# Reordering the head of the first projection and the recurrent gates' turns in a decoder layer on eight cores

### What is the reference?

```python
mod = (c @ w_mod + b_mod)                       # 6 vectors of 1024
sh1, sc1, g1, sh2, sc2, g2 = split(mod, 6)
h = rms_norm(x, norm_mix) * (1 + sc1) + sh1
u = h @ w_in                                    # conv 1024, q 512, k/v 6 x 128, gates 24, lru x 512, lru gate 512
# recurrent branch, 8 heads of 64:
xr = causal_depthwise_conv(u_lx, w_conv)        # width 4
r = sigmoid(xh @ w_a + b_a);  i = sigmoid(xh @ w_x + b_x)
log_a = -8 * r * softplus(-lam);  a = exp(log_a)
bterm = sqrt(-expm1(2 * log_a)) * (i * xr)
h_t = a_t * h_(t-1) + bterm_t                   # scan over the positions
y_lru = (h * gelu(u_lg)) @ w_o
# conv branch: a * sigmoid(g), width-31 depthwise conv, layer norm, silu, @ w_o
# attention branch: compressed, selected and windowed keys and values
merged = sum_b sigmoid(h @ w_merge + b)_b * y_b
x += g1 * (merged @ w_out);  x += g2 * SwiGLU(rms_norm(x) ...);  out = rms_norm(x, final_norm)
```

### What does the change do?

- **First stage.** The last turned tile (7) is copied by ScalarE, after the high half of lx0, and no longer by VectorE. TensorE's slice 0, first 512 positions, is taken term by term over the four channel groups: wh·HH first, waiting for HH and the high half only, then wl·HH, then wh·HL. Slice 1 is modulated and lowered in halves, and TensorE waits for each half of it.
- **Second stage, ScalarE.** root(1) moves from before kw's copy to behind the turn gates(2,0). root(2) moves from before gates(3,0) to behind gates(3,0) and `keep_v(1)`; `keep_v(1)` so comes ahead of `hidden(1)`.
- **Second stage, TensorE.** gates(2,1) goes ahead of the conv pair g0/g1. vw's turned values go ahead of `compress_in(1)`. `compress_out(1)` goes behind the pair g2/g3.

```diff
-        TURNED_BY_ACT, TURNED_BY_DVE = (1, 3, 5, 6), (0, 2, 4, 7)
+        TURNED_BY_ACT, TURNED_BY_DVE = (1, 3, 5, 6, 7), (0, 2, 4)
 # ScalarE
             turned_x(6)
             hi("lx0")
+            turned_x(7)
...
-                modulate(k, slice(0, S), 2)
+                if k == 1:
+                    modulate(k, positions(0), 1)
+                    modulate(k, positions(1), 1)
+                else:
+                    modulate(k, slice(0, S), 2)
...
             hidden(0)
-            lru_root(1)
             put_window(KALL[:, S:], unit_used("kw"), "kw_out")
             act.wait_ge(s["cout_mm"], 1)
             act.activation(KC[:, 0:NCMP], PS[:, 1, P:P + NCMP], ACT.Copy).then_inc(s["kvc_ready"], 1)
             lru_gates(2, 0)
+            lru_root(1)
             put_window(VWT[:], unit_used("vw"), "vw_out")
             lru_gates(2, 1)
             lru_decay(2)
             keep_v(0)
             gate_sigmoid(0)
+            lru_gates(3, 0)
+            keep_v(1)
             lru_root(2)
-            lru_gates(3, 0)
             hidden(1)
-            keep_v(1)
             lru_gates(3, 1)
 # TensorE
+            pe.wait_ge(s["xt_out_act"], TURNED_BY_ACT.index(6) + 1)
+            wh, wl = halves("lx0", 2)
+            for n, (w, h) in enumerate(((wh, HH), (wl, HH), (wh, HL))):
+                if n == 0:
+                    pe.wait_ge(s["w_hi"], SPLIT.index(AT["lx0"]) + 1)
+                    pe.wait_ge(s["h_hi"], 1)
+                elif n == 1:
+                    wait_unit(pe, "lx0")
+                else:
+                    pe.wait_ge(s["h_lo"], 1)
+                for c in range(CC):
+                    pe.matmul(PS[:, c, :], w[:, 0, c * P:(c + 1) * P], h[:, 0, positions(0)], start=(n == 0), stop=False)
             pe.wait_ge(s["xt_out_act"], len(TURNED_BY_ACT))
+            pe.wait_ge(s["xt_out_dve"], len(TURNED_BY_DVE))
...
-                    if k == 0 and half:
-                        pe.wait_ge(s["xt_out_dve"], len(TURNED_BY_DVE))
-                    pe.wait_ge(s["h_lo"], half + 1 if k == 0 else 2 * k + 2)
+                    if k == 0 and half == 0:
+                        continue
+                    pe.wait_ge(s["h_lo"], 2 * k + half + 1 if k < 2 else 2 * k + 2)
...
+            lru_gates(2, 1)
             conv_pair("g", 0, 0)
-            lru_gates(2, 1)
...
             lru_gates(3, 0)
-            compress_in(1)
             pe.wait_ge(s["vt_out"], 1)
             for k in range(KW // P):
                 last = pe.transpose(...)
             last.then_inc(s["vt_mm"], 1)
+            compress_in(1)
             lru_gates(3, 1)
-            compress_out(1)
             pe.wait_ge(s["vt_out"], 2)
             conv_pair("g", 1, 5)
+            compress_out(1)
             conv_pair("a", 1, 4)
 # VectorE
             h_low(0, positions(0), 1, 1)
-            turned_x(NB - 1)
             mod0_dot(2)
             h_low(0, positions(1), 2, 1)
...
-                h_low(k, slice(0, S), 2 * k + 2, 2)
+                if k == 1:
+                    h_low(k, positions(0), 3, 1)
+                    h_low(k, positions(1), 4, 1)
+                else:
+                    h_low(k, slice(0, S), 2 * k + 2, 2)
```

### Where does the old version spend its time?

How to read it: one execution, slowest core, us unless ns; L and a number is a source line. 1 busy time by engine, 2 the same in 40 slices (tenths; PEclk the granted TensorE clock), 3 DMA queues, 4 the chain that set the end, 5 groups by cost and what they waited for, 6 DMA issues and landing times.

```text
span 436.6 us, 5337 instructions; the slowest of 8 cores (433.0 to 436.6 us)
## 1 busy us (share of the span) xinstructions
PE 402.9 (92%) x1843; PEld 279.1 (64%) x1843; DVE 343.7 (79%) x613; ACT 240.2 (55%) x345; POOL 16.4 (4%) x65
## 2 busy tenths in 40 slices
PE   4758999999996998998999999999998999999992
PEld 1647888787785987654554344443466878888871
DVE  4788877969879958998888996546364999998955
ACT  4955558124774189365773333340254987877852
POOL 7500000000000100000000000000000000000000
PEclk9969999999998898999999999999999999999997
DMA  7999961117167299899956759759997999999931
GB/s 199 304 353 330 318 214 48 48 50 240 56 178 215 74 278 321 292 314 348 331 178 193 289 190 299 257 193 309 333 333 261 283 332 347 342 311 324 339 117 50
DMA packets 30270, 106.85 MB, mean 245 GB/s; under 512 B 3361, under 2 KB 4257, under 8 KB 30242
## 3 DMA queue, kind: packets, MB, share of 16 engines
q1 hardware_dynamic: 30242, 106.49, 75.2%
HBM read 105.96 MB, written 0.52 MB: 244 GB/s over the span
## 4 chain that ended last, share of the span: by engine, by line
PE 71%; DVE 9%; DMA 8%; ACT 7%; issue 3%; SPq 1%; DVEq 0%; ACTq 0%
PE PS L1098 16%; PE PS L970 12%; PE PS L1081 10%; PE PS L932 9%; PE PS L1342 6%; PE PS L1030 3%; PE PS L1296 3%; PE PS L1182 3%; PE PS L1166 3%; DMA X<-x 2%; DMA WM<-mod 2%; DVE LOU L379 2%; DMA RAWU<-mod_rest 2%; PE PS L1135 2%; DMA MP<-mod_rest 2%
## 5 line engine op out<-in xcount | busy, mean ns | idle before, releaser
L1098 PE MATMUL PS<-RAWU,OWNW 128*128 128x512 f32 x128 | 60.7, 608 | 0.6 <-DVE GM L1714 0.6
L1098 PEld LDWEIGHTS PS<-RAWU,OWNW 128*128 128x128 f32 x128 | 22.5, 189 | 26.0 <-issue 23.2
L832 ACT ACTIVATE PTR<-PS,SM 128x512 f32<-128x512 f32 x26 | 16.3, 684 | 34.1 <-PE PS L1166 27.2
L379 DVE TENSOR_TENSOR LOU<-RAWU,HIU 128x1024 fp32r<-128x1024 f32 x25 | 29.8, 1219 | 5.9 <-ACT HIU L373 5.8
L1532 DVE SCALAR_TENSOR_TENSOR CACC<-CVI,COLS,CACC 128x128 f32<-128x128 f32 x120 | 32.1, 342 | 0.0
L932 PE MATMUL PS<-HH,HIU 128*128 128x512 f32 x64 | 25.8, 404 | 5.5 <-DVE HL L1404 5.5
L1383 DVE CUSTOM_DVE_ANT_0 MP<-MP,CROW,COLS 128x1024 f32<-128x1024 f32 x20 | 24.9, 1279 | 7.0 <-DMA MP<-mod_rest 6.9
L373 ACT ACTIVATE HIU<-RAWU 128x1024 fp32r<-128x1024 f32 x25 | 25.6, 1051 | 1.1 <-DMA RAWU<-units 1.1
L970 PE MATMUL PS<-HH,HIU 128*128 128x512 f32 (+1 forms) x96 | 22.8, 382 | 3.5 <-ACT KALL L687 3.4
L932 PE MATMUL PS<-HH,LOU 128*128 128x512 f32 x64 | 25.6, 400 | 0.0
L932 PE MATMUL PS<-HL,HIU 128*128 128x512 f32 x64 | 25.5, 398 | 0.0
(11 more groups left out here) (317 smaller groups left out, 922.4 us busy)
## 6 DMA issues: line engine op xcount, KB each, us to landing
RAWU<-units SPq DMA_DIRECT2D x108, 512.0 KB, 9.3
MP<-mod_rest SPq DMA_DIRECT2D x20, 512.0 KB, 7.8
WM<-mod SPq DMA_DIRECT2D x16, 512.0 KB, 7.9
RAWY<-units SPq DMA_DIRECT2D x16, 512.0 KB, 8.5
RAWX<-units SPq DMA_DIRECT2D x16, 512.0 KB, 10.5
RAWU<-mod_rest SPq DMA_DIRECT2D x12, 512.0 KB, 6.3
X<-x SPq DMA_DIRECT2D x8, 512.0 KB, 6.8
GM<-b_merge SPq DMA_DIRECT2D x3, 512.0 KB, 7.2
```

The costliest lines, as they stand in the source:

```text
L379: dve.tensor_tensor(low_half(name), raw(name), high_half(name).bitcast(F32), ALU.subtract).then_inc(s["w_lo"], 1)
L832: last = act.activation(PTR[:, t % 3, g, :], ps, ACT.Exp, bias=NEGB[:, block:block + 1])
L1098: last = pe.matmul(out, h[:, k, first:first + P], w[:, i, :], start=(k == 0), stop=(k == nk - 1))
```

### How long did it take before?

| | us |
|---|---|
| median of 3 runs | 439.5 |
| lowest, highest | 438.13, 439.89 |
| the profiled execution | 438.44 |
| span of its slowest core (core 2) | 436.6 |
| spans of its eight cores | 433.0 to 436.6 |

### What did the forecast say?

TensorE, 71% of the last chain, was taken as the bound, with gains only where it idles, clocks low or later awaits another engine. Core 1: 436.4 - 1.85 - 3.7 = 430.85; median 439.5 - 5.75 = 433.75 us, range 431 to 437.

### Faster or slower?

| | before | after |
|---|---|---|
| median of 4 runs | 439.69 us | 432.61 us |
| lowest, highest | 438.13, 440.07 | 431.65, 433.9 |
| the profiled execution | 438.44 | 432.12 |
| span of its slowest core | 436.6 (core 2) | 430.4 (core 7) |
| mean of its eight spans | 434.95 | 429.4 |

A forecast was written before the change was run, and what follows sets the result against it.

The forecast's parts named there:

- The first stage: TensorE enters slice 2 at 40.95 instead of 42.80, its wait moved there from slice 1: 1.85 us on every core.
- The term for tile 7: First stage, VectorE: without its 1.22 us copy of turned tile 7, the second HL and later dots come 1.6 us earlier.
- the first term's early start: First stage, TensorE: first product at about 27.1, 1.5 us earlier, not passed on alone since slices 1 and 2 wait.
- kw's copy ahead of root(1): Second stage, before vw's products: TensorE wins 3.40 idle and 2.6 of clock, 6.0 us; on core 1, 5.2.
- root(2) behind gates(3,0): Second stage, ScalarE: a cost of 3.4 us; root(2) still ends 2.6 us earlier on core 2, 1.85 on core 1.
- the term of 2.25: Second stage, core 2: VectorE's idle 2.25 us for the query's high half goes; on core 1 it is 0.57.
- gates(2,1) ahead of the pair: Second stage: ScalarE gets these gates 4.4 us earlier beside kw's gain; VectorE's idle 4.70 before c = 2's head goes.
- The clock: TensorE behind new waits at slice 2, LGTOK and scores: no loss taken, 0 to 2.6 us kept possible for one.
- the rival in which each wait brings one: Clock falls 2.6 us at each of four new waits, 8.9 after slack: slower, 442.7 us; chance 0.05.
- The table switch: ScalarE at root(2): a switch costing 2.66 us, not a 1.28 load, adds 1.4: 435.15 us; chance 0.03.
- Which core is last: Core 1 becomes the slowest at 430.85 us, core 2 ends at 428.65; behind the maxima TensorE binds both stages as now.
- The rival of the late row: A w_mod row issued around 270 lands late: 1.8 us and a clock step up to 1.5 lost, 436.75 us; chance 0.18.

The follow-up runs named there:

- root(2) ahead: Changed kernel with root(2) kept ahead of gates(3,0) and keep_v(1) on ScalarE: 447.58 us (before 453.84); on another chip 459.51 us (changed kernel 460.9).
- the first series: Each stage's part alone on the kernel before (453.84 us): 451.94, 448.39; changed kernel with root(2) ahead of gates(3,0): 447.58, with w_mod rows earlier too: 445.33 us.
- the third series' chip: Kernel before 463.54 us, changed kernel 460.9; changed kernel with root(2) ahead of gates(3,0) 459.51, with rows earlier too 457.1, with rows earlier alone 456.25 us.

### Why was the prediction right, and where it wasn't?

**The first stage** gave what was said, by the way that was said. First product at 26.27 on core 7 and 26.59 on core 2 (27.1 forecast). HL of slice 2 comes 1.73 us earlier, counted from the first HL of the same core (13.40 before on core 2, from 27.77 to 41.17; 11.67 after), where 1.6 was the term. The wait moved from slice 1 to slice 2, where it is 0.92 to 0.94 on cores 1, 2, 5 and 6 (1.0 forecast). The other four show none: on core 7 the second and third term took 1.91 us each, against 1.76 and 1.09 on core 2, at a clock of 0.50 from 28 to 32 us against 0.76, so TensorE arrived just when HL was ready. On all eight cores TensorE enters slice 2 between 13.0 and 13.2 us behind the first HL, and 15.1 before: 2.0 us, where 1.85 were forecast. The term for tile 7 was undersized: taken back, it costs 2.1 us and not 1.6. That the first term's early start isn't worth its full 1.5 us was right, but 1.1 of it are needed.

**kw's copy ahead of root(1)** was the centre of the sum, and the run that takes it back shows that the wait hangs on it. Idle 3.40 gone, products 7.23 against 7.1 forecast, clock 1.00. root(1) at 137.01 (about 138 forecast), and nobody waits for it.

**root(2) behind gates(3,0).** The tail was to start 4.4 us earlier on core 2 with 3.4 idle ahead of it. It starts at 158.08 there, 4.84 earlier, after 4.12 idle. Its idle waits for c = 3's exponential vanished as forecast; of the query's high half 0.38 us are left on cores 1, 2, 5 and 6. The maxima start 7.94 us earlier on core 2 (1.85 + 6.1 = 7.95 forecast) and 5.60 on core 1 (5.55 forecast). That both agree to 0.1 us is in part luck: the tail came 0.4 to 0.5 us earlier than forecast, and the wait that was to vanish kept 0.38. On core 2 the term of 2.25 also had a cause that the prediction didn't name: the clock before was 0.79 there from 168 to 176 us, which is 1.7 us of full clock, and the other cores, without it, waited 0.57 to 0.59.

**gates(2,1) ahead of the pair** was given VectorE's idle 4.70 as its effect. The trace has the head earlier, but the move back cost nothing: what decides is root(2), behind gates(3,0). The step credited an earlier head that no later instruction could use.

**The clock** was taken at nothing behind the new waits, and that missed. Behind slice 2's wait of 0.93 it is 1.00, as said. The wait before LGTOK is 2.08 us (2 forecast) on most cores, and behind it the clock fell on cores 1, 2, 5 and 6 and stayed at 1.00 on the other four (waits of 1.94 to 2.09). The fall costs TensorE 1.7 us (0.57 over 4 us), of which the slack took all but the 0.4 to 0.5 us that show at the maxima; the prediction had put that slack at 1.5. So a fall was within what it kept as possible, and the rival in which each wait brings one is out by the time.

**The table switch** at 2.66 us, of the Trainium skill (ScalarE: Activation LUTs, What ACT_TABLE_LOAD costs), is out here as well: load at 155.30 of 1.28, Sqrt at 156.60, 0.02 behind its end.

**Which core is last** was the step that failed. Core 1, forecast at 430.85, ended at 427.8, and core 7 at 430.4. Behind the maxima "both stages are bound by TensorE as now" was wrong. The wait for the late row of w_mod changed by core, from 1.6 to 0.3 on core 1, and with it went the clock's fall behind it, 1.7 us: together 3.0, which is what core 1 came in below its forecast. Core 7 got what core 1 had lost, a wait of 1.66 and a fall of 1.7 us, and so ended last, if only by 0.1 us, although its maxima start first of all (193.38). Core 2 lost 0.8 to the wait and had no fall there. That the slowest span, 430.4, is so near to the 430.85 forecast for another core is therefore luck. The rival of the late row was real as a mechanism, and on core 7 it is just what it described, a wait of 1.8 with a clock step behind it; yet in the mean over the cores it cost 0.3 to 0.5 us more than before and not 3.0, since most cores had the wait already. The run that issues the rows earlier takes the wait away on all cores but one.

**The number.** The profiled execution was forecast at 432.7 and took 432.12. The median was forecast at 433.75 and is 432.61. The 5.75 came from two cores only; the other six had not been worked out. The mean of the spans fell by 5.55 and the slowest by 6.2, so 0.6 of it is the draw of which core is slow. Three small sums of the prediction are off, without a consequence: the late row's 1.8 and 1.5 make 3.3 and not 3.0, g3's products would start 19.2 and not 19.4 behind vw's end, and G - 3.4 on core 1 is 1.8 and not 1.85.

Open: what root(2) ahead and each single part are worth at the full clock. Core 5 of the first series has root(2) ahead at 2.1 us at the maxima, and no experiment ran at 0.98. Open too is why waits of the same length, about 2 us, brought a fall of the clock on four cores and none on the other four.

### What carries over to other kernels?

In an engine's list, put the copy that frees a bank ahead of any step that waits for a third engine: here one such move took away 3.40 us of idle time of TensorE and, on core 2, 2.6 us of its clock behind it, and by the run that takes it back it was 5.5 of 7.1 us on four cores and 3.0 over all eight. Price each moved step by what comes after its consumer: gates(2,1) came 3.3 us earlier and was worth nothing, because the same engine waits a few instructions on. Ask of a pair of early starts whether each needs the other: slice 2 needed both HL and TensorE early. And work out the clock behind a wait on more than one core: one and the same wait left it alone on four and halved it on four. When a stage has become earlier, read the loads behind it again; the next gain was one row less late, by an edit in the table of row loads.

### What did the runs show of the hardware that was not expected?

The chips differ in the granted clock under the same kernel: 0.975 to 0.985 by core in the kernel before, and 0.89 to 0.97 on the chips of the experiments, for which the same program took 453.8 to 463.5 us instead of 439.7. The difference lies in long dense stretches: on the chip of the result the clock is 1.00 from 290 to 420 us on every core, and on the third series' chip 0.85 to 0.87 there on cores 0, 3, 4 and 7 of the changed kernel. With it the bound moves: root(2) ahead brings the maxima 2.1 us forward on a core that has 0.92 from 172 to 184 us, and waits 3.13 us for TensorE on one that has 0.81 there.

The length of a wait alone did not say whether the clock falls behind it. TensorE's idle 0.93 us was followed by products at the full clock, and 3.40 by a stretch at 0.73. Between them it went both ways: about 2 us (1.94 to 2.09) was followed by the full clock on four cores and by about 3 us at half of it on the other four, 1.66 (core 7) and 1.61 (core 1, before) by a fall, and 1.61 (core 5) by none.
